# A fused hybrid encoder layer on eight cores: own tokens loaded by ScalarE's DMA queue instead of SyncE's

**Profiler page.** The page is one execution under the profiler, slowest core; times in us unless marked ns, Lnnn a source line. Parts: engine busy times, 40 slices in busy tenths (PEclk is TensorE's granted clock), DMA queues, the critical chain, the costliest instruction groups (busy, mean ns, idle before and its releaser), DMA issues.

```text
span 271.0 us, 5104 instructions; the slowest of 8 cores (269.9 to 271.0 us)
## 1 busy us (share of the span) xinstructions
PE 259.0 (96%) x2054; PEld 249.1 (92%) x2054; DVE 158.7 (59%) x410; ACT 80.5 (30%) x141; POOL 7.1 (3%) x24
## 2 busy tenths in 40 slices
PE   1799999999999999999999999999999999999994
PEld 1699899999999999899999999999999999999992
DVE  1452996580431662041223348888888888888783
ACT  2352830450610522111111172333234224313410
POOL 1000000000300000000001200000000000000000
PEclk9999999999999999999999999999999999999999
DMA  6999999999997697959999999999999999994002
GB/s 131 275 303 337 323 337 323 272 304 332 338 314 243 226 267 248 287 204 299 282 342 317 336 339 321 285 322 320 351 323 315 326 340 329 329 304 140 0 0 77
DMA packets 19030, 74.95 MB, mean 277 GB/s; under 512 B 1472, under 2 KB 2240, under 8 KB 19008
## 3 DMA queue, kind: packets, MB, share of 16 engines
q1 hardware_dynamic: 19008, 74.64, 86.4%
HBM read 74.11 MB, written 0.52 MB: 275 GB/s over the span
## 4 chain that ended last, share of the span: by engine, by line
PE 87%; DMA 5%; DVE 3%; SPq 2%; ACT 1%; issue 1%; DVEq 0%
PE psum L819 68%; PE psum L968 10%; PE psum L875 5%; DMA ring<-in_w_u 5%; SPq L354 1%; PE psum L905 1%; DVE split_lo L553 1%; PE psum L831 1%; SPq L350 1%; PE psum L890 0%; DVE scratch L799 0%; ACT L436 0%; PE psum L917 0%; DVE scratch L625 0%; DVE scratch L624 0%
## 5 line engine op out<-in xcount | busy, mean ns | idle before, releaser
L819 PEld LDWEIGHTS psum<-scratch,ring 128*128 128x128 f32 x704 | 81.9, 190 | 1.7
L819 PE MATMUL psum<-scratch,ring 128*128 128x130 f32 x704 | 82.2, 274 | 0.0
L819 PE MATMUL psum<-h,ring 128*128 128x130 f32 (+2 forms) x656 | 80.2, 278 | 0.9 <-ACT u L436 0.4
L819 PEld LDWEIGHTS psum<-h,ring 128*128 128x128 f32 x656 | 77.0, 191 | 2.1 <-issue 1.0
L553 DVE TENSOR_TENSOR split_lo<-ring,split_hi 128x2048 fp32r<-128x2048 f32 x11 | 25.1, 2284 | 0.0
L436 ACT ACTIVATE scratch<-psum,const_sb 128x130 f32<-128x130 f32 (+1 forms) x25 | 9.2, 373 | 53.5 <-PE psum L819 53.5
L737 DVE TENSOR_TENSOR scratch<-psum,scratch 128x130 f32<-128x130 f32 x16 | 4.7, 294 | 31.7 <-PE psum L819 31.2
L530 ACT ACTIVATE parts_hi<-scratch 128x128 fp32r<-128x128 f32 x22 | 6.8, 310 | 52.4 <-DVE scratch L791 52.4
L430 ACT ACTIVATE split_hi<-ring 128x2048 fp32r<-128x2048 f32 x11 | 20.9, 1897 | 0.0
L968 PE MATMUL psum<-split_hi,parts_hi 128*128 128x512 f32 x44 | 19.0, 432 | 0.5 <-DVE parts_lo L793 0.5
L819 PE MATMUL psum<-ring 128*128 128x130 f32 x64 | 12.4, 363 | 7.2 <-DMA ring<-in_w_kq 6.1
(11 more groups left out here) (134 smaller groups left out, 267.8 us busy)
## 6 DMA issues: line engine op xcount, KB each, us to landing
ring<-in_w_up SPq DMA_DIRECT2D x22, 1024.0 KB, 11.1
ring<-in_w_down SPq DMA_DIRECT2D x11, 1024.0 KB, 12.5
ring<-in_w_a SPq DMA_DIRECT2D x6, 1024.0 KB, 20.5
ring<-in_w_ga SPq DMA_DIRECT2D x8, 768.0 KB, 18.5
ring<-in_w_gc SPq DMA_DIRECT2D x8, 768.0 KB, 6.6
ring<-in_w_gb SPq DMA_DIRECT2D x8, 768.0 KB, 6.3
ring<-in_w_out SPq DMA_DIRECT2D x4, 1024.0 KB, 9.5
ring<-in_w_svv SPq DMA_DIRECT2D x5, 512.0 KB, 18.4
```

The costliest lines, as they stand in the source:

```text
L819: mm = pe.matmul(bank(z % 4, width), ring[:, n % RING, at + k * P:at + (k + 1) * P], moving[:, k, first:first + width], start=k == 0, stop ...
```

**Old kernel.**

| | us |
|---|---|
| time before, median of 2 runs | 294.13 |
| the two runs | 272.39 and 315.87 |
| the profiled execution, its time | 272.94 |
| the profiled execution, span of its slowest core (core 4) | 271.0 |
| spans of its 8 cores | 269.9 to 271.0 |
| TensorE busy | 259.0 (96%) |
| VectorE busy | 158.7 (59%) |
| ScalarE busy | 80.5 (30%) |
| DMA | 74.95 MB, mean 277 GB/s |

**Computes.**

```python
def hybrid_layer(x, ...):
    h = rmsnorm(x, mix_norm_g)
    z = h @ w_in + b_in
    a_b, a_c, a_h, q, k, v, s_u, s_v, gate = jnp.split(z, SPLIT_POINTS, axis=-1)
    y_a = a_b * causal_dwconv(a_c * a_h, conv_a_w)
    y_b = sliding_window_attention(q, k, v, q_norm_g, k_norm_g, attn_sink)
    y_c = spatial_gating(jax.nn.gelu(s_u), jax.nn.gelu(s_v), sgu_norm_g, sgu_w, sgu_b)
    branches = jnp.stack([y_a, y_b, y_c], axis=2)
    proj = jnp.einsum('bsnc,ncd->bsnd', branches, w_branch)
    gates = jax.nn.sigmoid(gate.reshape(B, S, N_BRANCH, D_MODEL))
    x = x + jnp.sum(gates * proj, axis=2) @ w_out
    hf = rmsnorm(x, ffn_norm_g)
    up = causal_dwconv(hf @ w_up, conv_f_w)
    g, val = jnp.split(up, 2, axis=-1)
    return x + (jax.nn.silu(g) * val) @ w_down
```

**Change tried.** The four loads of `xo` leave SyncE's list and are issued by ScalarE ahead of its first activation, so that they travel on a second DMA queue. SyncE keeps the constants and all weights in their order, beginning with the constants. No computation, buffer or semaphore changes.

```diff
-            def load_x(n):
-                sp.dma_start(xo[:, 2 * n:2 * n + 2, :], x_own[n]).then_inc(x_in[n], 16)
-
             def load_q(j, first, past, done):
                 at = j % 2 * BLOCK
                 sp.dma_start(ring[:, j // 2, at + first:at + past], w_kq[1 + j][:, first:past]).then_inc(done, 16)
 
-            load_x(0)
             sp.dma_start(const_sb[:, 0:C_HEADS], const[:, 0:C_HEADS]).then_inc(const_in, 16)
             load_q(0, 0, BLOCK // 2, first_in[0])
-            load_x(1)
-            load_x(2)
             load_q(0, BLOCK // 2, BLOCK, first_in[1])
-            load_x(3)
             load_q(1, 0, BLOCK, unit_in[0])
             load_q(2, 0, BLOCK, first_in[2])
             load_q(3, 0, BLOCK, unit_in[1])
             sp.dma_start(xp[:, :, :], x_prev).then_inc(xp_in, 16)
             load(2)
...
@@ block.scalar
+            for n in range(4):
+                act.dma_start(xo[:, 2 * n:2 * n + 2, :], x_own[n]).then_inc(x_in[n], 16)
             for n in range(4):
                 act.wait_ge(x_in[n], 16)
                 act.activation(x_sq[:, 2 * n:2 * n + 2, :], xo[:, 2 * n:2 * n + 2, :], ACT.Square).then_inc(x_squared, 1)
```

**Forecast.** The prediction took the landing of the first u weights to bound the first 20 us, and TensorE the rest. 272.4 - 3 (earlier dense work) + 2 (most not kept) = 271.4, taken as 271.5 us, range 269.8 to 273.2.

**Effect.** Run time stayed within half a per cent, up by 0.35%.

| | before | after |
|---|---|---|
| time, median of all runs, us | 272.87 (19 runs) | 273.83 (20 runs) |
| the profiled execution, its time, us | 272.94 | 273.91 |
| span of its slowest core, us | 271.0 (core 4) | 271.9 (core 7) |
| spans of its 8 cores, us | 269.9 to 271.0 | 269.9 to 271.9 |
| TensorE busy on that core, us | 259.0 | 257.7 |

After against before is 1.0035, with a 95% interval of 1.0022 to 1.0048: 0.35% slower, 0.95 us. From here on the times before come from many runs, in place of the two that were known at first. In some executions the chip granted one die or both a lower clock (the 315.87 us before the change is one, the profiled execution of the last experiment another), and such times are left out of the ratios and of the times given for the experiments.

A forecast was written before the change was run, and what follows sets the result against it.

The forecast's parts named there:

- the term of 3 us that was taken off: First 20 us: chunks all in by 7 to 8 us, dense work begins at 9 to 10 us, some 3 us earlier.
- the 1 us by which earlier issues and two queues were to bring the u weights forward: First u weights, landing at 20.16 us before: issues 1.7 us earlier and two queues bring them about 1 us forward.
- The strongest way to the slower side: Start: chunks take DMA time from first query weights, longer u wait costs TensorE rate; about 273.5 us, no own chance given.
- two queues fill each other's gaps: First 12.5 us, at 203 GB/s against 290 after: two queues help bring the u weights about 1 us forward.

The follow-up runs named there:

- the last experiment: Against the kernel with one transfer of own tokens as 128 long rows: issued only once the first half of query weight 0 landed; tokens landed at 14.6 us, time not given.

**Why the prediction was wrong.**

The main cause of the measured 0.35%: the last of the four chunks of own tokens lands 2.3 us later than before, because on a queue of its own it shares the DMA engines with the query weights, nearly row for row, where on the single queue it was issued ahead of the second query weight. Core medians put the square of the fourth chunk at 9.5 us before and 11.8 us after. From 2 to 10 us ScalarE's queue moved 553 packets and 0.53 MB while SyncE's moved 577 and 1.24 MB. The four chunks have 512 rows of 1056 bytes. Counted in the packets of all cores, 1.55 to 1.93 MB of constants and weights (median 1.68) had started by the time the last token row did, where before the change it was 0.86 to 1.25 MB (median 0.92). The extra 0.76 MB, at the 0.31 MB per us that the engines move from 8 to 12 us after the change, make 2.4 us: an estimate, beside the measured 2.3 us. Most of the 2.3 us are then absorbed, because before the change TensorE had waited 2.0 us for the next stage's weights.

**The steps that failed.** The first is the term of 3 us that was taken off. The prediction said that with four issues out of SyncE's list the chunks would all be in by 7 to 8 us, and dense work (query products 1 to 3) would begin at 9 to 10 us. It took the time of issue for what sets the landing. The fourth chunk was issued as early as forecast, at 2.12 us, but landed at 10.6 to 12.8 us (median 11.8), and query products 1 to 3 began at 13.6 us on the median, against 11.4 us before. Issue had not been the limit there; the bytes ahead were, and the change gave up the order in which the tokens passed the weights. The second is the 1 us by which earlier issues and two queues were to bring the u weights forward. They landed at 19.21 us on the median against 19.45 us, 0.24 us earlier, and that gain was worth nothing, as TensorE came to them later still.

**What shows that it is the other queue.** With SyncE held from query weight 1 on until the fourth chunk was in, and nothing else changed, the chunk landed at 8.2 to 8.9 us. With the roles of the two engines exchanged it landed at 10.6 us, so ScalarE as issuer isn't the main cause; what makes the 1.2 us up to 11.8 us is open. Split into 1, 2 and 4 transfers of 512 rows in all, the last part of the tokens landed at 6.9, 8.4 and 11.8 us, with 104 to 196, 232 to 452 and 584 to 678 rows of the other queue beside them. As 8 transfers of 1024 rows half as long it landed at 18.0 us, beside 1080 to 1246.

**What shows that it goes by rows, though not by them alone.** A single transfer of the tokens issued into a full backlog of SyncE landed at 19.2 us as 512 rows of 1056 bytes and at 14.6 us as 128 rows of 4224 bytes. In the first, 252 packets of tokens went beside 258 of weights over 4 us. In the second, each long row had 1.3 to 2.0 weight rows beside it, and from first row to last it took 4.1 to 5.2 us in place of 8.3 to 9.9, half and not a quarter. A single early transfer of either form landed by 7.7 us. The Trainium skill, "DMA: Bandwidth & Descriptors", section "Queues, rings and completion order", states that each DMA engine goes round its queues at packet granularity, several descriptors at a time. The traces agree in that rows of both queues move in the same stretches, in nearly equal numbers where the token rows are short. They don't resolve how many rows go in one turn. The same page's section "Issuing engines are not separate DMA queues" in the Trainium skill says that issuing from several engines saves only sequencer time; the 206 against 203 GB/s of the first 12.5 us agree.

**What held.** The prediction said that the start of stage u is set by the landing of its weights and not by TensorE, so that most of a shift of the dense work isn't kept. It held for the kernel before, and the slack that it names took up most of a shift, the other way round. After the change it holds no longer: TensorE comes to u last. Products 1 to 3 began 2.2 us later and took 0.65 us longer, but before the change TensorE had waited 2.0 us (median) for u, and that wait is gone: 2.2 + 0.65 - 2.0 is 0.85 us, and u begins 0.7 us later. The 0.65 us are nearly all a slower pace of TensorE at the start of these products, behind its waits for tokens. On the median of the cores 10.5 of the 48 matmuls of products 1 to 3 come 0.21 to 0.22 us apart in place of 0.11, against 4.5 before the change; 6 matmuls more at 0.1 us each make 0.6 us. How much of that the longer wait made isn't shown: the slowest core before had 17 such matmuls behind a last wait of 0.70 us, the slowest core after 14 behind one of 2.69 us. The median span grows by 0.55 us, the slowest core's by 0.9 us, the time by 0.95 us. With the tokens as one early transfer of long rows, products 1 to 3 began 0.5 us later than before and u still began 0.5 us earlier, and the kernel took 0.9955 of before (0.9925 to 0.9986; by the medians 0.8 us). So a gain near the 1 us of the prediction was there to be had by another form of the transfer. With two transfers of short rows u began 1.0 us earlier on the median, but no gain clear of noise was left in the time (0.9994, 0.9971 to 1.0017).

**The strongest way to the slower side** in the prediction came near the measured 273.8 us with its 273.5 us, partly by luck: it had the two queues compete, but with the first query weights as those that lose, and a longer wait for u that costs TensorE rate. The tokens lost, no core waits for u, and the slow matmuls stand behind the waits for tokens. TensorE's first matmul did come later, too (7.0 us against 6.1 us on the median), but that set nothing: TensorE waited for tokens afterwards.

**The gaps.** The prediction let two queues fill each other's gaps. A stretch with little DMA traffic is still there: on the slowest core 37 and 34 GB/s in the two halves from 4.5 to 5.5 us before, 52 and 46 GB/s in the same halves after. On four of the eight cores before the change it came about 1 us earlier. What makes it isn't known.

**What to carry to other kernels.**

A second DMA queue is no faster lane: while both had work, a transfer on it paid largely by its number of rows, so that 1 KB rows next to mostly 4 KB weight rows got 0.27 of 1.19 MB. On a single queue the order of issue is roughly the priority, and it is lost when the urgent transfer moves to another queue. Where a second queue is used for something urgent, make it one transfer, issued before the other queue fills (6.9 us with short rows, 6.3 with long ones, against 11.8 as four); if the other queue is full already, few long rows help (14.6 us against 19.2). And ask of each stage which landing ends it: here a shift of 2.2 us in the tokens moved the kernel by less than 1 us, as the weights of the next stage had left TensorE 2 us of waiting.

**What the runs showed of the hardware that was not expected.**

- A transfer issued by one engine while the other has megabytes queued didn't begin at once: issued at 3.91 us, its first rows moved at 8.4 us, 4.5 us later, and over all cores of the three kernels with late tokens it was 3.6 to 5.0 us. With empty queues the first token rows moved 1.0 us after the issue on one queue and 1.2 to 2.2 us with two. The cause is open.
- A table load of ScalarE stands behind the DMA issues ahead of it: 2.60 us with four issues in front, 1.22 us with one, 0.73 us with none. The first square came at 4.1 us on the median in place of 3.0, and nothing on the way to the fourth chunk waited for it.
- After TensorE has waited, its matmuls at first come at about half the rate. Windows of the slowest core after the change (us, busy us of PE, PEld, DVE, ACT, POOL, PEclk, DMA share, GB/s):

```profile
12.00:14.00 2.00, 0.83 (x4) 0.83 (x4) 1.11 (x5) 0.42 (x1) 0.00 (x0) 1.00 0.96 311
14.00:16.00 2.00, 2.00 (x11) 2.00 (x11) 0.00 (x0) 1.07 (x1) 0.00 (x0) 1.00 1.06 357
16.00:18.00 2.00, 2.00 (x12) 2.00 (x12) 1.34 (x3) 0.58 (x2) 0.00 (x0) 1.00 0.93 290
18.00:20.00 2.00, 2.00 (x20) 2.00 (x19) 1.89 (x10) 1.82 (x4) 0.00 (x0) 1.00 1.00 279
```

TensorE is busy throughout from 14 us on, but gets through 11 and 12 matmul records in 2 us and then 20, with the granted clock (PEclk) at 1.00 in all rows. The Trainium skill, "TensorE: Matmul & The Clock Gate", Part 1, states that the array runs at 1.2 GHz after idling and at 2.4 GHz once kept busy. The ratio of the rates agrees with it and the column doesn't show it, so the cause is left open. By the count of slow matmuls above it accounts for about 0.6 of the 0.65 us by which products 1 to 3 took longer after the change; no run took it apart.
